# A PEER layer's gate grids kept by pair of expert blocks in DRAM, and the expert stage's first loads issued in the gate stage

## The chip, the cores and the metric

The kernel runs on all 8 cores of one Trainium2 chip. The metric is device time in microseconds (us) of the slowest core. Each core has TensorE (PE, with its weight loads PEld), VectorE (DVE), ScalarE (ACT), GpSimd (POOL) and SyncE (SP), and 16 DMA engines that serve the queues of SyncE (q1), ScalarE (q10) and GpSimd (q0).

## The reference

A two-layer decoder: a gated DeltaNet layer, then an attention layer, each followed by a PEER expert layer. The change is in the first layer's PEER, which every core computes for all 512 tokens:

```python
def block(xb):                                    # xb [512, 1024]
    q = (xb @ w_q).reshape(tb, 8, 2, 128)
    sc = einsum('thpd,hpnd->thpn', q, sub_keys)   # 128 keys in each half
    top_s, top_i = lax.top_k(sc, 16)
    ...                                           # best 16 of the 256 sums, per head
    ids = ...                                     # 128 experts of 16384 per token
    gate = softmax(best_s)
    hid = einsum('td,ted->te', xb, u_tab[ids])
    act = gate * gelu(hid)
    return einsum('te,ted->td', act, v_tab[ids])
```

An expert's number is (first key, second key), 128 x 128.

## The kernel before

The last 128 of the 512 tokens gather their experts' rows by indirect DMA (`DotRows`, `MixRows`: GpSimd fetches 512 KB at a time, VectorE multiplies). The other 384 tokens (`DENSE`) are done densely: the 16384 experts are 128 blocks of 128, for each block TensorE computes x times u (a "hide", 24 matmuls of 384 columns), ScalarE the gelu, VectorE multiplies by a gate that is zero where a token did not choose the expert, and TensorE adds act times v into the output (a "mix", 18 matmuls of 512 columns). Fp32 operands are split in a high and a low part, the high one by ScalarE (`split_u`, `split_v`, `high`), the low one by VectorE.

There are three stages, each a block of programs for the five engines with a barrier behind it:

- `peer_select`: the scores, the top-k, and the first 64 hides, whose gelu results ("u values") go to the DRAM tensor `early`.
- `peer_gates` (name p0g): it builds the gates. 384 tokens are 96 batches of 4, 16 batches to a grid of 64 tokens. For a batch VectorE writes the one-hot tiles `mark`, `hot` and `first`, ScalarE widens `mark` into `second` (`widen`, two batches ahead), TensorE multiplies first by second (L2173, 4 matmuls), and ScalarE copies the result into `grid` (L2211), a tile of 32 KB per partition. After each 16th batch ScalarE issues the grid's 4 MB store to `gates` (L2215). Among it go 28 more hides, one after every fourth batch and four at the end. ScalarE issues each one's store to `early` one block late (`keep`, L2189), and before it overwrites one of the three `gel` tiles it waits for that tile's store. At the end ScalarE waits for all stores.
- `peer_experts` (name p0e): the last 36 hides and the 128 mixes. SyncE issues all loads in the order of the loop over m: u block, u values (`ge`), gates of two blocks (`g_early`, `g_late`), v block. An instruction in a queue goes when those ahead of it have gone.

In DRAM, `gates` is `[P, GRIDS, NKEYS, GRID]` = [128, 6, 128, 64] floats: a grid's store writes 32 KB in one piece for each partition, and the load for two blocks reads 6 pieces of 512 bytes for each partition.

Of the kernel before, what the change touches and what calls it, by code (L numbers as in the profile page):

```python
# [1865 lines left out]


def peer_select(nc, c, name, h, hTh, hTl, w_q, keysT_in, giT, ids, gate, x_last, hid_last, u_tab, uT_tab, early):

# [185 lines left out]

def peer_gates(nc, c, name, h, hTh, hTl, ids, gate, x_last, hid_last, weight, giT, u_tab, uT_tab, gates, early):

# [4 lines left out]
    N = GRIDS * BATCHES  # L2062
    SLOTS, MARKS, WIDEN_AHEAD, BANKS, ROWS = 4, 2, 2, 6, 6
    RAWS, GELS = 3, 3
# [8 lines left out]
    with Stage(nc, name) as s:  # L2073
# [24 lines left out]
        done_part = slice(0, DOTS_EARLY + DOTS_MIDDLE)  # L2098
        rows = lambda ap: ap.rearrange("p k n -> p (k n)")
        assert BATCH * P == BANK  # L2100
        with s.block() as block:
            @block.sync
            def _(sp):
                for n in range(BLOCKS):

                    if n >= RAWS:
                        sp.wait_ge(u_low, n - RAWS + 1)
                    sp.dma_start(rows(u[n % RAWS][:]), uT_tab[EARLY + n]).then_inc(load_u[n % RAWS], 16)

            @block.gpsimd  # L2110
# [68 lines left out]
            def _(act):  # L2179
# [17 lines left out]

                nc.scalar.mul(h[:], h[:], ALPHA).then_inc(scaled, 1)
                for i in range(WIDEN_AHEAD):
# [3 lines left out]
                for i in range(N):  # L2203
                    g, b = i // BATCHES, i % BATCHES
                    if i + WIDEN_AHEAD < N:
                        widen(i + WIDEN_AHEAD)

                    if b == 0 and g >= 2:
                        act.wait_ge(stored[g % 2], 16 * (g // 2))
                    act.wait_ge(spread, i + 1)  # L2210
                    nc.scalar.copy(grid[g % 2][:, :, BATCH * b:BATCH * (b + 1)],  # L2211
                                   bank[i % BANKS][:].rearrange("p t n -> p n t")).then_inc(filled, 1)
                    if b == BATCHES - 1:
                        act.wait_ge(filled, i + 1)
                        act.dma_start(gates[:, g:g + 1, :, :], grid[g % 2][:].unsqueeze(1)).then_inc(stored[g % 2], 16)  # L2215
                    for n in range(first_after[i], first_after[i + 1]):
                        if n:
                            keep(n - 1)
                        act.wait_ge(hid, n + 1)

                        if n >= GELS:
                            act.wait_ge(kept[n % GELS], 16 * (n // GELS))
                        nc.scalar.activation(gel[n % GELS][:], hps[n % 2][:], ACT.Gelu).then_inc(gelued, 1)
                        if n + 2 < BLOCKS:
                            split_u(n + 2)
# [5 lines left out]
                for odd in range(2):  # L2231
                    act.wait_ge(stored[odd], 16 * len(range(odd, GRIDS, 2)))
                act.wait_ge(scaled, 1)


def peer_experts(nc, c, name, hTh, hTl, acc, x_last, ids, gate, hid_last, weight, u_tab, uT_tab, v_tab, gates, early):

# [25 lines left out]
    def block_of(m):  # L2263
        return EARLY + BLOCKS + late_of[m] if m in late_of else early_before[m]

    with Stage(nc, name) as s:
# [3 lines left out]
        uTl = [s.sb(f"uTl{i}", [P, KC, P], F32R) for i in range(2)]  # L2270
        v = [s.sb(f"v{i}", [P, D]) for i in range(RAW_V)]
        vh = [s.sb(f"vh{i}", [P, D], F32R) for i in range(VS)]
        vl = [s.sb(f"vl{i}", [P, D], F32R) for i in range(VS)]
        g_early = [s.sb(f"g_early{i}", [P, GRIDS, 2, GRID]) for i in range(GATES_EARLY)]
        g_late = [s.sb(f"g_late{i}", [P, GRIDS, 2, GRID]) for i in range(GATES_LATE)]
        ge = [s.sb(f"ge{i}", [P, DENSE]) for i in range(RAW_E)]
        gel = [s.sb(f"gel{i}", [P, DENSE]) for i in range(2)]
# [9 lines left out]
        load_u = [s.sem(f"load_u{i}") for i in range(RAW_U)]  # L2287
        v_loaded = [s.sem(f"v_loaded{i}") for i in range(RAW_V)]
        load_g_early = [s.sem(f"load_g_early{i}") for i in range(GATES_EARLY)]
        load_g_late = [s.sem(f"load_g_late{i}") for i in range(GATES_LATE)]  # L2290
        load_e = [s.sem(f"load_e{i}") for i in range(RAW_E)]
        u_high, u_low, v_high, v_low = (s.sem(n) for n in ("u_high", "u_low", "v_high", "v_low"))
# [10 lines left out]
        with s.block() as block:  # L2303
            @block.sync
            def _(sp):
# [196 lines left out]
def peer_layer(nc, c, name, h, w_q, keysT, u_tab, uT_tab, v_tab, gates, early):  # L2502

    with Stage(nc, f"{name}h") as s:
        hTh, hTl = s.sb("hTh", [P, KC, SEQ], F32R), s.sb("hTl", [P, KC, SEQ], F32R)
        x_last = s.sb("x_last", [P, D])
        ids, gate = s.sb("ids", [P, STEPS], U32), s.sb("gate", [P, STEPS])
        hid_last, weight = s.sb("hid_last", [P, STEPS]), s.sb("weight", [P, STEPS])
        with Stage(nc, f"{name}k") as s1:
            giT = s1.sb("giT", [P, 3, DENSE])  # L2510
            peer_select(nc, c, f"{name}s", h, hTh, hTl, w_q, keysT, giT, ids[:], gate[:], x_last[:], hid_last, u_tab, uT_tab, early)
            peer_gates(nc, c, f"{name}g", h, hTh, hTl, ids, gate, x_last[:], hid_last, weight, giT, u_tab, uT_tab, gates, early)
        peer_experts(nc, c, f"{name}e", hTh, hTl, h, x_last[:], ids, gate, hid_last, weight, u_tab, uT_tab, v_tab, gates, early)
# [60 lines left out]
```

## Time and profile before

| | |
|---|---|
| runs | 2626.08, 2668.08, 2467.29 us; median 2626.08 |
| the profiled execution's own time | 2474.91 us |
| its span on the slowest core, core 3 | 2473.2 us |
| spans of the 8 cores | 2436.4 to 2473.2 us |
| gate stage on core 3 | 1050.3 to 1326 us |
| expert stage on core 3 | 1326 to about 2040 us |
| busy over the span: PE, DVE, ACT, POOL | 86%, 63%, 31%, 32% |

The profiled execution is near the lowest of the three runs, and 6% under their median. All times below are microseconds from the start of its span on core 3. A queue's row (SPq, ACTq) gives the time that the issuing engine spent on a DMA's issue, not the transfer.

### The profile page before, as it was taken

Reading aid. Unit: us, or ns where it says so; the run is one execution under the profiler, and the core shown is the slowest. Engines: PE = TensorE matmul, PEld = TensorE weight load, DVE = VectorE, ACT = ScalarE, POOL = GpSimd, SP = SyncE. Lnnn points to the kernel's source line nnn. Section 1 sums busy time; section 2 is a strip of 40 time slices with the busy share of each in tenths; the row PEclk is TensorE's granted clock in tenths of the full one; section 3 lists DMA queues with packets and bytes.
Section 4 is the critical chain, followed back from the end, with each engine's and each line's share of the span. In section 5 each row is a group of like instructions: output and inputs, shape, how many; then the busy total and the mean of one; then the engine's idle time right before and its main releaser. Section 6 shows DMA issues by size and latency. Waiting matters only on the chain. (4 is left out here: it accounts for less than half of the span.)

```text
span 2473.2 us, 29459 instructions; the slowest of 8 cores (2436.4 to 2473.2 us)
## 1 busy us (share of the span) xinstructions
PE 2118.0 (86%) x10899; PEld 1800.7 (73%) x10899; DVE 1561.2 (63%) x3112; ACT 776.4 (31%) x1285; POOL 787.2 (32%) x468
## 2 busy tenths in 40 slices
PE   6998788876999898788995889999999994986685
PEld 5886688865889788788994778887888883556332
DVE  3531755533797477598882768776876774347864
ACT  2233233332223323265551334333333332310100
POOL 2431100022236777632231334332323321001360
PEclk9999999988999999998787999999999997985798
DMA  4330000022225667589987999999999875228896
GB/s 121 97 91 1 2 1 1 1 86 72 83 90 153 199 217 234 163 259 284 285 280 260 309 300 317 323 312 307 318 316 319 282 231 176 108 70 287 299 336 252
DMA packets 208350, 484.93 MB, mean 196 GB/s; under 512 B 16432, under 2 KB 129552, under 8 KB 198992
## 3 DMA queue, kind: packets, MB, share of 16 engines
q1 hardware_dynamic: 147728, 236.87, 30.6%
q0 software_dynamic: 46224, 201.87, 24.7%
q10 hardware_dynamic: 14256, 44.31, 5.3%
q8 instruction: 87, 1.43, 0.2%
q14 instruction: 55, 0.45, 0.1%
HBM read 437.38 MB, written 45.61 MB: 195 GB/s over the span
## 5 line engine op out<-in xcount | busy, mean ns | idle before, releaser
L1856 POOL DMA_INDIRECT p0e_v_rows<-in_v_dram,p0h_ids x128 | 190.0, 1484 | 285.3 <-DVE trunk_h L1864 237.9
L2364 PE MATMUL p0e_ops<-p0e_vh,p0e_acth 128*128 128x512 f32 x768 | 240.9, 395 | 39.6 <-DVE p0e_actl L2457 39.6
L2364 PE MATMUL p0e_ops<-p0e_vl,p0e_acth 128*128 128x512 f32 x768 | 239.6, 393 | 0.0
L2364 PE MATMUL p0e_ops<-p0e_vh,p0e_actl 128*128 128x512 f32 x768 | 239.1, 393 | 0.0
L1815 PE MATMUL p0s_qps<-p0h_hTh,p0s_high 128*128 128x384 f32 x512 | 180.9, 353 | 39.1 <-POOL p0s_low L1932 39.1
L1932 POOL TENSOR_TENSOR p0s_low<-p0s_raw,p0s_high 128x1024 fp32r<-128x1024 f32 x64 | 178.0, 2783 | 105.4 <-ACT p0s_high L2004 105.1
L2387 ACT CAST p0e_vh<-p0e_v 128x1024 fp32r<-128x1024 f32 x128 | 134.3, 1049 | 214.8 <-DMA p0e_v<-in_v_dram 199.4
L2364 PEld LDWEIGHTS p0e_ops<-p0e_vh,p0e_acth 128*128 128x128 f32 x768 | 145.1, 190 | 69.6 <-DVE p0e_vl L2465 39.2
L2465 DVE TENSOR_TENSOR p0e_vl<-p0e_v,p0e_vh 128x1024 fp32r<-128x1024 f32 x128 | 156.1, 1219 | 60.5 <-ACT p0e_vh L2387 60.3
L1815 PE MATMUL p0s_qps<-p0h_hTh,p0s_low 128*128 128x384 f32 x512 | 176.0, 344 | 0.0
L1815 PE MATMUL p0s_qps<-p0h_hTl,p0s_high 128*128 128x384 f32 x512 | 175.8, 343 | 0.0
L2364 PEld LDWEIGHTS p0e_ops<-p0e_vl,p0e_acth 128*128 128x128 f32 x768 | 146.1, 190 | 31.5
L2364 PEld LDWEIGHTS p0e_ops<-p0e_vh,p0e_actl 128*128 128x128 f32 x768 | 145.7, 190 | 31.1
L1864 DVE SCALAR_TENSOR_TENSOR trunk_h<-p0e_v_rows,p0h_weight,trunk_h 128x1024 f32<-128x1024 f32 x128 | 163.6, 1278 | 0.2
L2173 PE MATMUL p0g_bank<-p0g_first,p0g_second 128*128 128x128 f32 x768 | 114.4, 311 | 30.5 <-issue 16.4
L1815 PEld LDWEIGHTS p0s_qps<-p0h_hTh,p0s_high 128*128 128x128 f32 x512 | 99.3, 194 | 51.6 <-POOL p0s_low L1932 51.2
L2173 PEld LDWEIGHTS p0g_bank<-p0g_first,p0g_second 128*128 128x128 f32 x768 | 108.4, 222 | 36.0 <-issue 22.0
L1832 POOL DMA_INDIRECT p0g_u_rows<-in_u_dram,p0h_ids x56 | 77.7, 1387 | 174.8 <-DVE p0g_u_rows L1839 158.9
L1718 POOL DMA_INDIRECT ownp_rows<-in_uv_dram,ownp_ids x44 | 54.8, 1245 | 188.3 <-DVEq L1589 160.4
L1832 POOL DMA_INDIRECT p0e_u_rows<-in_u_dram,p0h_ids x36 | 45.6, 1267 | 212.6 <-DVE p0e_u_rows L1839 207.2
L211 POOL TENSOR_TENSOR gdnp_low<-gdnp_raw,gdnp_high 128x2048 fp32r<-128x2048 f32 x16 | 73.7, 4608 | 123.9 <-ACT gdnp_high L206 123.9
L2020 ACT ACTIVATE p0s_gel<-p0s_qps 128x384 f32<-128x384 f32 x64 | 31.5, 491 | 222.3 <-PE p0s_qps L1815 222.3
(527 smaller groups left out, 5248.8 us busy)
## 6 DMA issues: line engine op xcount, KB each, us to landing
p0e_v<-in_v_dram SPq DMA_DIRECT2D x128, 512.0 KB
p0s_raw<-in_uT_dram SPq DMA_DIRECT2D x64, 512.0 KB
gates<-p0g_grid ACTq DMA_DIRECT2D x6, 4096.0 KB
p0e_u<-in_uT_dram SPq DMA_DIRECT2D x36, 512.0 KB
p0e_ge<-early SPq DMA_DIRECT2D x92, 192.0 KB
p0e_g_early<-gates SPq DMA_DIRECT2D x46, 384.0 KB
gdnp_raw<-in_a_w_in_dram SPq DMA_DIRECT2D x16, 1024.0 KB
p0g_u<-in_uT_dram SPq DMA_DIRECT2D x28, 512.0 KB
```

The costliest lines, as they stand in the source:

```text
L211: self.nc.gpsimd.tensor_tensor(flat(self.low[n % 2][:]), flat(self.raw[n % 2][:]), flat(self.high[n % 2][:]).bitcast(F32), ALU.subtract).t ...
L1718: self.nc.gpsimd.indirect_dma_start(self.rows[i % self.ring], None, self.uv, bass.IndirectOffsetOnAxis(ap=self.ids[:, i:i + 1], axis=0)).t ...
L1815: return self.nc.tensor.matmul(out, w[:, k, :], x[:, k, 0:DENSE], start=(i == 0), stop=(i == self.steps - 1))
L1832: self.nc.gpsimd.indirect_dma_start(self.rows[i % self.ring][:], None, self.u_tab, bass.IndirectOffsetOnAxis(ap=self.ids[:, at:at + 1], ax ...
L1856: self.nc.gpsimd.indirect_dma_start(self.rows[i % self.RING][:], None, self.v_tab, bass.IndirectOffsetOnAxis(ap=self.ids[:, i:i + 1], axis ...
L1864: self.nc.vector.scalar_tensor_tensor(self.acc, self.rows[i % self.RING][:], self.weight[:, i:i + 1], self.acc, ALU.mult, ALU.add).then_in ...
L1932: nc.gpsimd.tensor_tensor(uTl[n % 2], u[n % RAWS].rearrange("p (k n) -> p k n", n=P), uTh[n % 2].bitcast(F32), ALU.subtract).then_inc(u_lo ...
L2020: nc.scalar.activation(gel[n % 2][:], hps[n % 2][:, 0:DENSE], ACT.Gelu).then_inc(gelued, 1)
L2173: last = nc.tensor.matmul(bank[b][:, m, :], second[r][:, m, :], first[r][:, m, :], start=True, stop=True)
L2364: last = nc.tensor.matmul(ops[t][half][:], lhsT[m % ACTS][:, at], rhs[m % VS][:, half * BANK:(half + 1) * BANK], start=(m == 0 and n == 0) ...
L2387: nc.scalar.copy(vh[m % VS][:], v[m % RAW_V][:]).then_inc(v_high, 1)
L2465: nc.vector.tensor_tensor(vl[m % VS][:], v[m % RAW_V][:], f32(vh[m % VS][:]), ALU.subtract).then_inc(v_low, 1)
```

## The change

`gates` becomes [128, 64, 6, 2, 64]: the two blocks that are loaded together lie together for all six grids. A load reads one piece of 3072 bytes for each partition, a grid's store writes 64 pieces of 512 bytes for each partition. The first five grids are still stored by ScalarE, the sixth by SyncE. SyncE also issues, in the gate stage, the loads of the first two v blocks (ahead of the last store), the first two `ge` tiles (behind it) and the first gates tile (when all grids are stored); their tiles are allocated for the whole layer. The scaling of h (128x4096) at the head of the gate stage becomes four pieces inside it. The `first`/`second` tiles go from 4 to 3, the gathered rows' tiles from 6 to 4.

```diff
+class ExpertsAhead:
+    V, E = 2, 2
+    def __init__(self, nc, s, uT_tab, v_tab, early, gates):
...
+        self.v = [s.sb(f"v{i}", [P, D]) for i in range(self.V)]
+        self.ge = [s.sb(f"ge{i}", [P, DENSE]) for i in range(self.E)]
+        self.g = s.sb("g_early0", [P, GRIDS, 2, GRID])
...
+    def load_v(self, sp):
+        for i in range(self.V):
+            sp.dma_start(self.v[i][:], self.v_blocks[i]).then_inc(self.v_loaded[i], 16)
+    def load_early(self, sp):
+        for i in range(self.E):
+            sp.dma_start(self.ge[i][:], self.early[i]).then_inc(self.ge_loaded[i], 16)
+    def load_gates(self, sp):
+        sp.dma_start(self.g[:], self.gates[:, 0, :, :, :]).then_inc(self.g_loaded, 16)
 # peer_gates
-    SLOTS, MARKS, WIDEN_AHEAD, BANKS, ROWS = 4, 2, 2, 6, 6
+    SLOTS, MARKS, WIDEN_AHEAD, BANKS, ROWS = 3, 2, 2, 6, 4
+        in_pairs = lambda ap: ap.rearrange("p (a b) n -> p a b n", b=2)
 # block.sync, behind the loop over the u blocks
+                ahead.load_v(sp)
+                sp.wait_ge(filled, N)
+                last = GRIDS - 1
+                sp.dma_start(gates[:, :, last, :, :], in_pairs(grid[last % 2][:])).then_inc(stored[last % 2], 16)
+                ahead.load_early(sp)
+                for odd in range(2):
+                    sp.wait_ge(stored[odd], 16 * len(range(odd, GRIDS, 2)))
+                ahead.load_gates(sp)
 # block.scalar
-                nc.scalar.mul(h[:], h[:], ALPHA).then_inc(scaled, 1)
                 for i in range(N):
                     g, b = i // BATCHES, i % BATCHES
+                    if b == BATCHES // 2 and g < TT:
+                        nc.scalar.mul(h[:, g, :], h[:, g, :], ALPHA).then_inc(scaled, 1)
-                    if b == BATCHES - 1:
+                    if b == BATCHES - 1 and g + 1 < GRIDS:
                         act.wait_ge(filled, i + 1)
-                        act.dma_start(gates[:, g:g + 1, :, :], grid[g % 2][:].unsqueeze(1)).then_inc(stored[g % 2], 16)
+                        act.dma_start(gates[:, :, g, :, :], in_pairs(grid[g % 2][:])).then_inc(stored[g % 2], 16)
-                act.wait_ge(scaled, 1)
+                act.wait_ge(scaled, TT)
 # peer_experts
-                        sp.dma_start(tiles[pair % depth][:], gates[:, :, block_of(m):block_of(m) + 2, :]).then_inc(loaded[pair % depth], 16)
+                        sp.dma_start(tiles[pair % depth][:], gates[:, block_of(m) // 2, :, :, :]).then_inc(loaded[pair % depth], 16)
-                    if m not in late_of:
+                    if m not in late_of and early_before[m] >= ahead.E:
                         load_early(m)
-                    load_gates(m)
-                    load_v(m)
+                    if m:
+                        load_gates(m)
+                    if m >= ahead.V:
+                        load_v(m)
 # yoco_trunk
-    gates = nc.dram_tensor("gates", [P, GRIDS, NKEYS, GRID], F32).ap()
+    gates = nc.dram_tensor("gates", [P, NKEYS // 2, GRIDS, 2, GRID], F32).ap()
```

SyncE's issues from the last u blocks of the gate stage to the first ones of the expert stage; names before <- are the tile written, after it the source, then the shape of the transfer. Before:

```order
L2108 DMA p0g_u<-in_uT_dram 128x1024 x28
L2101 UNCONDITIONAL_BRANCH
L2304 UNCONDITIONAL_BRANCH
L2310 DMA p0e_u<-in_uT_dram 128x1024
L2335 DMA p0e_ge<-early 128x384
L2322 DMA p0e_g_early<-gates 128x6x128
L2328 DMA p0e_v<-in_v_dram 128x1024
L2335 DMA p0e_ge<-early 128x384
L2328 DMA p0e_v<-in_v_dram 128x1024
L2335 DMA p0e_ge<-early 128x384
```

and now:

```order
L2136 DMA p0g_u<-in_uT_dram 128x1024 x28
L1885 DMA p0h_v<-in_v_dram 128x1024 x2
L2141 DMA gates<-p0g_grid 8192x1x128
L1889 DMA p0h_ge<-early 128x384 x2
L1892 DMA p0h_g_early<-gates 128x768
L2129 UNCONDITIONAL_BRANCH
L2342 UNCONDITIONAL_BRANCH
L2348 DMA p0e_u<-in_uT_dram 128x1024
L2373 DMA p0e_ge<-early 128x384
L2360 DMA p0e_g_early<-gates 128x768
```

Five loads and the last grid's store now stand ahead of the stage's end (the two branches), and a gates load is one piece per partition instead of six. The expert stage's queue begins with the same u block.

ScalarE's instructions around the first grid's store, before:

```order
L2196 CAST p0g_second<-p0g_mark 128x512
L2211 COPY p0g_grid<-p0g_bank 128x128x4
L2215 DMA gates<-p0g_grid 128x8192
L2189 DMA early<-p0g_gel 128x384
L2223 ACTIVATE p0g_gel<-p0g_hps 128x384
```

and now:

```order
L2233 CAST p0g_second<-p0g_mark 128x512
L2249 COPY p0g_grid<-p0g_bank 128x128x4
L2253 DMA gates<-p0g_grid 8192x1x128
L2226 DMA early<-p0g_gel 128x384
L2261 ACTIVATE p0g_gel<-p0g_hps 128x384
```

Nothing changes place here; the store is 8192 pieces of 128 floats instead of 128 of 8192, and a store of u values is queued directly behind it.

## Rows read from the trace of the kernel before

**Rows 1.** Stretches of core 3: length; busy PE, PEld, DVE, ACT, POOL; clock; DMA share; GB/s.

```profile
1050.00:1294.00 244.00, 218.97 (x1330) 213.69 (x1331) 219.48 (x415) 141.09 (x241) 76.56 (x55) 0.83 0.88 277
1294.00:1330.00 36.00, 21.42 (x111) 20.78 (x110) 10.80 (x16) 5.44 (x9) 3.68 (x5) 0.87 0.61 219
1330.00:1400.00 70.00, 47.32 (x196) 39.48 (x197) 35.97 (x48) 18.29 (x26) 21.53 (x18) 0.82 0.95 303
1400.00:1700.00 300.00, 288.03 (x1339) 248.16 (x1339) 217.26 (x279) 101.52 (x148) 104.93 (x73) 0.98 0.98 314
1700.00:2040.00 340.00, 338.12 (x1581) 291.37 (x1580) 253.57 (x312) 121.88 (x172) 106.57 (x71) 1.00 0.91 294
```

**Rows 2.** Waits, gate stage, 1050 to 1294 us: total, times, longest.

```profile
ACT p0g_gel L2223 <- DMA early<-p0g_gel: 29.7, 5, 8.0
...
DVE p0g_mark L2135 <- ACT p0g_second L2196: 15.9, 11, 3.9
...
DVE p0g_u_rows L1839 <- DMA p0g_u_rows<-in_u_dram,p0h_ids: 3.0, 2, 2.7
```

**Rows 3.** Timeline of ScalarE from the first grid's store: start, length, what, [idle before].

```profile
1094.52 0.33 ACTq L2215 DMA_DIRECT2D gates<-p0g_grid  x1
...
1120.51 0.49 ACT L2223 ACTIVATE p0g_gel<-p0g_hps 128x384 f32<-128x384 f32 x1 [7.99 <-DMA early<-p0g_gel]
```

**Rows 4.** Timeline of VectorE behind that wait of ScalarE.

```profile
1122.51 0.42 DVE L2135 TENSOR_TENSOR p0g_mark<-p0g_keys,p0g_picks 128x512 bf16<-128x512 bf16 x1 [3.89 <-ACT p0g_second L2196]
```

**Rows 5.** Timeline of TensorE behind that wait of ScalarE.

```profile
1122.58 1.83 PE L2173 MATMUL p0g_bank<-p0g_first,p0g_second 128*128 128x128 f32 x7 [8.10 <-issue]
```

**Rows 6.** DMA queues, 1050 to 1324 us: packets, MB, share of 16 engines (q10: ScalarE's).

```profile
q10 hardware_dynamic: 4752, 30.48, 34.0%
```

**Rows 7.** DMA queues, 1324 to 2041 us (q1: SyncE's, q0: GpSimd's).

```profile
q1 hardware_dynamic: 87040, 129.26, 56.6%
q0 software_dynamic: 23616, 85.99, 37.0%
```

**Rows 8.** Timeline of SyncE's DMA issues at the start of the expert stage.

```profile
1326.23 0.33 SPq L2310 DMA_DIRECT2D p0e_u<-in_uT_dram  x1
...
1333.44 3.77 SPq L2328 DMA_DIRECT2D p0e_v<-in_v_dram  x1
...
1347.33 2.86 SPq L2322 DMA_DIRECT2D p0e_g_early<-gates  x1
1350.23 9.96 SPq L2328 DMA_DIRECT2D p0e_v<-in_v_dram  x1
```

**Rows 9.** Every DMA issue of two lines: ns least/median/most, first and last start us.

```profile
L2215 ACTq DMA_DIRECT2D gates<-p0g_grid x6: 326/327/327, 1094.5 to 1293.1; - x6
...
L2328 SPq DMA_DIRECT2D p0e_v<-in_v_dram x128: 327/772/10848, 1327.8 to 2024.4; - x128
```

**Rows 10.** Timeline of ScalarE from the last grid's store into the expert stage.

```profile
1293.08 0.33 ACTq L2215 DMA_DIRECT2D gates<-p0g_grid  x1
...
1313.68 0.49 ACT L2223 ACTIVATE p0g_gel<-p0g_hps 128x384 f32<-128x384 f32 x1 [11.46 <-DMA early<-p0g_gel]
...
1330.64 1.04 ACT L2380 CAST p0e_uTh<-p0e_u 128x1024 fp32r<-128x1024 f32 x1 [6.67 <-DMA p0e_u<-in_uT_dram]
1339.67 1.04 ACT L2387 CAST p0e_vh<-p0e_v 128x1024 fp32r<-128x1024 f32 x1 [7.98 <-DMA p0e_v<-in_v_dram]
```

**Rows 11.** Timeline of TensorE: its first product of the expert stage.

```profile
1342.59 0.76 PE L2364 MATMUL p0e_ops<-p0e_vh,p0e_acth 128*128 128x512 f32 x1 [19.83 <-DVE p0e_actl L2457]
```

**Rows 12.** TensorE's waits, 1300 to 2050 us: total, times, longest.

```profile
PE p0e_ops L2364 <- DVE p0e_actl L2457: 39.6, 6, 19.8
...
PE p0e_hps L1815 <- DVE p0e_uTl L2461: 4.1, 2, 2.2
```

**Rows 13.** Timeline of ScalarE at the head of the gate stage.

```profile
1050.34 3.62 ACT L2198 ACTIVATE trunk_h<-trunk_h 128x4096 f32<-128x4096 f32 x1 [5.21 <-PEq L72]
...
1055.28 1.05 ACT L2185 CAST p0g_uTh<-p0g_u 128x1024 fp32r<-128x1024 f32 x1 [0.22 <-DMA p0g_u<-in_uT_dram]
```

More of the change, by code:

```diff
@@ L1865, in mix @@
                                             ALU.mult, ALU.add).then_inc(self.used, 1)
+class ExpertsAhead:
+    V, E = 2, 2
+    def __init__(self, nc, s, uT_tab, v_tab, early, gates):
+        self.nc, self.early, self.gates = nc, early, gates
+        self.v_blocks = v_tab.rearrange("(b p) d -> b p d", p=P)
+        self.v = [s.sb(f"v{i}", [P, D]) for i in range(self.V)]
+        self.ge = [s.sb(f"ge{i}", [P, DENSE]) for i in range(self.E)]
+        self.g = s.sb("g_early0", [P, GRIDS, 2, GRID])
+        self.v_loaded = [s.sem(f"v_loaded{i}") for i in range(self.V)]
+        self.ge_loaded = [s.sem(f"ge_loaded{i}") for i in range(self.E)]
+        self.g_loaded = s.sem("g_early0_loaded")
+    def load_v(self, sp):
[6 more added lines that the diff above has]
+        sp.dma_start(self.g[:], self.gates[:, 0, :, :, :]).then_inc(self.g_loaded, 16)
 def peer_select(nc, c, name, h, hTh, hTl, w_q, keysT_in, giT, ids, gate, x_last, hid_last, u_tab, uT_tab, early):
@@ L2053, in _, with peer_gates @@
                 dve.wait_ge(dots.dotted, DOTS_EARLY)
-def peer_gates(nc, c, name, h, hTh, hTl, ids, gate, x_last, hid_last, weight, giT, u_tab, uT_tab, gates, early):
+def peer_gates(nc, c, name, h, hTh, hTl, ids, gate, x_last, hid_last, weight, giT, u_tab, uT_tab, gates, early, ahead):
     BATCH = 4
@@ L2232, in _, with peer_experts @@
                     act.wait_ge(stored[odd], 16 * len(range(odd, GRIDS, 2)))
-                act.wait_ge(scaled, 1)
-def peer_experts(nc, c, name, hTh, hTl, acc, x_last, ids, gate, hid_last, weight, u_tab, uT_tab, v_tab, gates, early):
+                act.wait_ge(scaled, TT)
+def peer_experts(nc, c, name, hTh, hTl, acc, x_last, ids, gate, hid_last, weight, u_tab, uT_tab, v_tab, gates, early, ahead):
     VS, ACTS = 4, 4
@@ L2270, in peer_experts @@
         uTl = [s.sb(f"uTl{i}", [P, KC, P], F32R) for i in range(2)]
-        v = [s.sb(f"v{i}", [P, D]) for i in range(RAW_V)]
+        v = ahead.v + [s.sb(f"v{i}", [P, D]) for i in range(ahead.V, RAW_V)]
         vh = [s.sb(f"vh{i}", [P, D], F32R) for i in range(VS)]
         vl = [s.sb(f"vl{i}", [P, D], F32R) for i in range(VS)]
-        g_early = [s.sb(f"g_early{i}", [P, GRIDS, 2, GRID]) for i in range(GATES_EARLY)]
+        g_early = [ahead.g] + [s.sb(f"g_early{i}", [P, GRIDS, 2, GRID]) for i in range(1, GATES_EARLY)]
         g_late = [s.sb(f"g_late{i}", [P, GRIDS, 2, GRID]) for i in range(GATES_LATE)]
-        ge = [s.sb(f"ge{i}", [P, DENSE]) for i in range(RAW_E)]
+        ge = ahead.ge + [s.sb(f"ge{i}", [P, DENSE]) for i in range(ahead.E, RAW_E)]
         gel = [s.sb(f"gel{i}", [P, DENSE]) for i in range(2)]
@@ L2287, in peer_experts @@
         load_u = [s.sem(f"load_u{i}") for i in range(RAW_U)]
-        v_loaded = [s.sem(f"v_loaded{i}") for i in range(RAW_V)]
-        load_g_early = [s.sem(f"load_g_early{i}") for i in range(GATES_EARLY)]
+        v_loaded = ahead.v_loaded + [s.sem(f"v_loaded{i}") for i in range(ahead.V, RAW_V)]
+        load_g_early = [ahead.g_loaded] + [s.sem(f"load_g_early{i}") for i in range(1, GATES_EARLY)]
         load_g_late = [s.sem(f"load_g_late{i}") for i in range(GATES_LATE)]
-        load_e = [s.sem(f"load_e{i}") for i in range(RAW_E)]
+        load_e = ahead.ge_loaded + [s.sem(f"load_e{i}") for i in range(ahead.E, RAW_E)]
         u_high, u_low, v_high, v_low = (s.sem(n) for n in ("u_high", "u_low", "v_high", "v_low"))
@@ L2508, in peer_layer @@
         hid_last, weight = s.sb("hid_last", [P, STEPS]), s.sb("weight", [P, STEPS])
+        ahead = ExpertsAhead(nc, s, uT_tab, v_tab, early, gates)
         with Stage(nc, f"{name}k") as s1:
@@ L2511, in peer_layer @@
             peer_select(nc, c, f"{name}s", h, hTh, hTl, w_q, keysT, giT, ids[:], gate[:], x_last[:], hid_last, u_tab, uT_tab, early)
-            peer_gates(nc, c, f"{name}g", h, hTh, hTl, ids, gate, x_last[:], hid_last, weight, giT, u_tab, uT_tab, gates, early)
-        peer_experts(nc, c, f"{name}e", hTh, hTl, h, x_last[:], ids, gate, hid_last, weight, u_tab, uT_tab, v_tab, gates, early)
+            peer_gates(nc, c, f"{name}g", h, hTh, hTl, ids, gate, x_last[:], hid_last, weight, giT, u_tab, uT_tab, gates, early, ahead)
+        peer_experts(nc, c, f"{name}e", hTh, hTl, h, x_last[:], ids, gate, hid_last, weight, u_tab, uT_tab, v_tab, gates, early, ahead)
 def yoco_trunk(nc, x, positions, a_w_in, a_conv_w, a_a_log, a_dt_bias, a_norm_g, a_w_out, kv_w_a, kv_norm_g,
```

## The prediction

> **What bounds the kernel now.** I read the stretches of core 3 first [rows 1]. In the gate stage, 1050 to 1294, VectorE is busy 219.5 of 244 us and TensorE 219.0: both are nearly full, and each needs ScalarE between two batches. The DMA engines are at 0.88. From 1294 to 1330, the end of the gate stage and the way into the next, TensorE has 21.4 us of work, and in the 70 us behind it 47.3. From 1400 to 2040 it is busy 626 of 640 us: the expert stage is TensorE's once it runs, though the DMA engines stand at 0.91 to 0.98. So the places where time can be won or lost are the gate stage, where whatever stops ScalarE stops two full engines, and the seam.
>
> The waits say who is late [rows 2]: in the gate stage ScalarE waits 29.7 us, five times, for stores of u values, and VectorE 15.9 us for ScalarE's widened tile. The timeline shows one such case: the first grid's store is issued at 1094.5 in 0.33 us, and the u values queued behind it have landed only by 1120.5, 26 us later [rows 3]. ScalarE stood still for 8.0 us; behind it VectorE stood 3.9 us [rows 4] and TensorE 8.1 [rows 5]. This is the price list for stops of ScalarE: VectorE has some 4 us of work ready, TensorE none.
>
> **The new layout, stores.** The DMA time first. In the gate stage ScalarE's queue took 34.0% of 274 us, 93.2 us, for 30.48 MB: 3.06 us per MB, 12.8 us for a grid of 4.19 MB [rows 6]. No store of 512-byte pieces is in the trace; the nearest rows are the gates loads of the expert stage, 25.2 MB in 512-byte pieces. GpSimd's queue, all pieces of 4096 bytes, took 37.0% of 717 us for 85.99 MB, 3.085 us per MB; SyncE's took 56.6%, 405.8 us, for 129.26 MB [rows 7]. Of these 104.1 MB are v, u and u values, at 3.085 us 321.0 us; 84.8 are left for the 25.2 MB, 3.37 us per MB. So a grid's store in 512-byte pieces takes 14.1 us of the engines, 1.3 more than now; five of them 7 us, in a stage where the engines have 12% free. By itself that is nothing. A write in small pieces could cost up to twice this, 28 us, which I keep for the range.
>
> One page speaks against this half of the change: the Trainium skill, "DMA: Bandwidth & Descriptors", "Why small descriptors are slow (HBM only)", counts about 3 cycles over the beats of 32 bytes for each piece, which makes 19 for 512 bytes against 131 for 4096, 16% more per byte. An estimate by that page would be 14.9 us for the store where the row says 14.1.
>
> What I take to matter is the count. A store had 128 pieces and now has 8192, and ScalarE issues it. The trace has no DMA of nearly so many pieces, but it shows an issuing engine held up: at the head of the expert stage SyncE hands over 2304 pieces within 7 us, from 1326.2 on, then the issue of one v block takes 3.8 us, and at 1350.2, behind a gates load of 768 pieces, 9.96 us [rows 8], where such an issue otherwise takes 0.33 (the least of 128; the longest is 10.8) [rows 9]. So about 2000 pieces can be ahead of the engines, and what is more must wait at the issuing engine. For 8192 pieces that is three quarters of the time in which the store drains. That time: 14.1 us, the traffic that is under way when it is issued (two gathers and a u block, 1.57 MB, 4.8 us) and some 2 us to start, 21 us; three quarters are 16. The ends: 0.3 us, as now [rows 9], if the queue takes the whole list, and 0.75 x 35 = 26 with writes at twice the price. I take 16, because the held issues of rows 8 are of the same kind. Queued behind the issue on ScalarE are the store of u values, the gelu, the next u split and the next widened tile, and for these VectorE and TensorE wait. By rows 4 and 5 a stop of 16 us costs VectorE 12 and TensorE 16; with both 90% busy I take 14. Five stores: **+70**. What goes in exchange: when ScalarE is free again the store is nearly through, so the 29.7 us of waits for u values go. Of VectorE's 15.9 us [rows 2] I count 14 back: **-14**. The gate stage: +56.
>
> **Its head.** The scaling of h, 3.6 us, stood ahead of everything on ScalarE. The u split behind it waited for its load until 1055.3 in any case [rows 13]: nothing gained. The four pieces, 0.9 us each, lie in grids where ScalarE is busy 141 of 244 us [rows 1]: nothing lost; uncovered they would be 3.6.
>
> **Fewer tiles.** VectorE waited 3.0 us for gathered rows with 6 tiles [rows 2]. With 4 a gather still has two blocks of time, 2 x 10 us. A slot less lets VectorE run one batch less ahead of TensorE, but it is as full as TensorE and seldom ahead. Both 0; 5 in the range.
>
> **The seam.** From the last grid (store issued at 1293.1) to the first product of the next stage (1342.6) are 49.5 us [rows 10, 11]. In it ScalarE waits 11.5 us for u values queued behind the grid's store. Now SyncE issues that store, behind a u block and two v blocks, 1.57 MB or 4.8 us; with 14.1 for itself and the last gathers, 2.1 MB or 6.4 us, and 2 to start it lands 27 us after the last copy. The four last hides are on ScalarE's queue and done before that, so this store now ends the stage, where the chain of u values did. Then 2 us for the barrier, 4.4 for the late u block, which is loaded as now (1326.2 to 1330.6, [rows 8, 10]), and the splits. ScalarE no longer waits 8.0 us for v [rows 10]; u split, u low, gating, v low and act low are some 5 us. Together 27 + 2 + 4.4 + 5 = 38.4: **-11**, between -4 and -18.
>
> **The expert stage.** Besides that first wait of 19.8 us TensorE waits 39.6 - 19.8 + 4.1 = 23.9 us [rows 12], nearly all while the stage fills, with the DMA engines at 0.95 [rows 1]. There are now 1.84 MB fewer to load in it (two v, two u-value tiles, one gates tile), 5.7 us at 3.085, and a gates load holds SyncE with 128 pieces instead of 768. In the whole stage the loads cost 25.2 x (3.37 - 3.085) = 7 us less, hidden under TensorE. I take 10 of the 23.9 back: **-10**, between 0 and -24.
>
> **The sum.** 2474.9 + 56 - 11 - 10 = 2510 us, 1.4% over the profiled execution's own time. That execution is within 0.3% of the lowest of the three runs, 2467.29; the median of the three, 2626.08, is 6% higher, and my numbers are not for such a run. 2% is about what a measurement of this kernel can tell from no change: 2425 and 2524.
>
> **Rivals.** First: the queue takes the 8192 pieces and ScalarE goes on. For it: the issue of a whole grid takes 0.33 us now [rows 9], and a gates load of 768 pieces is handed over in 2.9 us even when the queue is full [rows 8]. Against it: that issue had 128 pieces, and the v block behind the 768 was held 10 us. Then the stores cost 1.3 us each, and the waits for u values grow by as much: +7. 2475 + 7 - 11 - 10 = 2461, and 2444 if the expert stage gives all it can.
>
> Second, slower by more than 2%: the store drains slower than its bytes say. Its pieces are now 8 times smaller than those of the gathers and u blocks, which were 8 times smaller than the store's. If the engines take turns between queues by pieces, the store waits for the others' instead of holding them up. A store that takes 35 us holds ScalarE 26 and costs 24; five 120, less 14: 2475 + 106 - 21 = 2560. It decides from 17 us lost per store. Against it: once ScalarE stands still the others' traffic ends within 5 us, and the engines are the store's alone. The Trainium skill, same page, "Queues, rings and completion order", has the engines go round between queues packet by packet, which is the rule for this.
>
> Third, the change misses its aim: the filling of the expert stage is bound by v and the gathers, not by gates, and nothing of the 10 us comes back. 2475 + 56 - 11 = 2520.
>
> **How the numbers follow.** ScalarE held as I have it, with the third rival as its upper part: 0.53, 2485 to 2540. The first rival 0.27, 2440 to 2470. The second 0.17, 2540 to 2600. 0.03 for more than 2% faster by something not seen. The range from 2450 to 2570 leaves out about 2 in 10. Slower by over 2%: 0.17 and a fifth of 0.53, 0.27. Faster by over 2%: 0.04, since even all gains with no hold come to -35 us or 1.4%. Within 2%: 0.69.
>
> **What would show it.** The rows of ScalarE's grid issues: five of 12 to 20 us instead of 0.33, each with TensorE idle for as long, and the gate stage 50 us longer. If they read under 3 us, the first rival holds. SyncE's own issue of the last grid would be as long. The waits for u values should be gone from the gate stage. From the last grid's store to the first product: some 38 us. In the expert stage: TensorE's waits behind the first one down from 24 to about 14, and SyncE's longest v issue shorter. I am wrong above all if the hold is not there, or if VectorE and TensorE have more work stored up than rows 4 and 5 say.

## The result: 2.7% slower, and the profile after

| | before | after |
|---|---|---|
| undisturbed runs, us | 2467.29, 2483.53 | 2539.41, 2539.67, 2540.04 |
| ratio after/before, 95% interval | | 1.0273 [1.0235, 1.0311] |
| the profiled execution's span, slowest core | 2473.2 | 2538.3 (core 7) |

In the other runs (2626 and 2668 us before, 2675 after) a die ran at a lower clock; they are left out. The forecast was 2510, inside a range that reached to 2570.

The slowest core's span grew by 65 us, the mean of the eight cores' spans by 71.9 (2453.4 to 2525.3); before, the cores lay further apart. The means say where it went. The gate stage is counted from the first copy into a grid to the last, the seam from there to the first product of the expert stage, the expert stage from its first product to its last, and the rest from there to the end of the span. What lies ahead of the gate stage is 1.4 us shorter.

| us | gate stage | seam | expert stage | the rest |
|---|---|---|---|---|
| before | 222.1 | 51.4 | 703.9 | 419.1 |
| after | 305.1 | 46.1 | 695.3 | 423.3 |
| difference | +83.0 | -5.3 | -8.6 | +4.2 |
| forecast | +56 | -11 | -10 | 0 |

The stretches of core 7 after, with the columns of [rows 1]: length, busy PE, PEld, DVE, ACT, POOL, clock, DMA share, GB/s.

```profile
1050.00:1370.00 320.00, 205.03 (x1329) 199.19 (x1330) 215.46 (x411) 144.12 (x244) 68.86 (x51) 0.82 0.70 206
1370.00:1406.00 36.00, 21.66 (x113) 20.70 (x111) 13.88 (x21) 5.55 (x9) 7.23 (x7) 0.83 0.99 298
1406.00:1476.00 70.00, 56.36 (x240) 47.38 (x241) 44.30 (x57) 23.07 (x33) 27.73 (x23) 0.87 1.00 321
1476.00:1776.00 300.00, 293.90 (x1376) 251.98 (x1375) 228.17 (x291) 105.03 (x154) 99.66 (x77) 1.00 0.99 323
```

The gate stage has the same work as in [rows 1], 215 us of VectorE's and 205 of TensorE's, but takes 320 us instead of 244. It isn't short of transfers (the DMA share fell from 0.88 to 0.70), and TensorE's granted clock is as before (0.82 against 0.83). In the 70 us behind the seam TensorE does 56.4 us of work where it did 47.3.

The waits of the gate stage after, core 7, 1050 to 1360 us: total, times, longest.

```profile
PE p0g_bank L2210 <- issue: 103.0, 16, 20.5
ACT p0g_gel L2261 <- issue: 101.8, 5, 21.2
DVE p0g_mark L2172 <- ACT p0g_second L2233: 81.4, 5, 17.1
DVE p0g_first L2181 <- PE p0g_bank L2210: 15.4, 9, 3.4
DVE p0g_u_rows L1839 <- DMA p0g_u_rows<-in_u_dram,p0h_ids: 2.8, 2, 2.3
```

The wait for stores of u values that led [rows 2] with 29.7 us is gone. In its place stand five stops of ScalarE, 101.8 us, and VectorE's wait for the widened tile is 81.4 us instead of 15.9. "Issue" means that no semaphore kept ScalarE: it was busy handing over a DMA. The timeline from the first grid's store shows which (start, length, what, [idle before]):

```profile
1094.95 0.60 ACTq L2253 DMA_DIRECT2D gates<-p0g_grid  x1
1095.59 19.65 ACTq L2226 DMA_DIRECT2D early<-p0g_gel  x1
1115.35 0.49 ACT L2261 ACTIVATE p0g_gel<-p0g_hps 128x384 f32<-128x384 f32 x1 [20.43 <-issue]
1117.35 0.43 DVE L2172 TENSOR_TENSOR p0g_mark<-p0g_keys,p0g_picks 128x512 bf16<-128x512 bf16 x1 [16.32 <-ACT p0g_second L2233]
1117.39 0.28 PEld L2210 LDWEIGHTS p0g_bank<-p0g_first,p0g_second 128*128 128x128 f32 x1 [20.69 <-issue]
1117.42 0.55 PE L2210 MATMUL p0g_bank<-p0g_first,p0g_second 128*128 128x128 f32 x1 [20.53 <-issue]
```

The store of 8192 pieces is itself handed over in 0.60 us. The next DMA of the same queue, 128 pieces of u values, takes 19.65 us, and gelu, u split and widened tile stand behind it. VectorE loses 16.3 us to that and TensorE 20.5: by the price list of [rows 4, 5], VectorE has some 4 us stored up and TensorE nothing. All DMA issues of three lines after (ns least, median, most; first and last start), and the landing of the five grid stores:

```profile
L2226 ACTq DMA_DIRECT2D early<-p0g_gel x28: 321/326/20500, 1075.8 to 1394.9; - x28
...
L2253 ACTq DMA_DIRECT2D gates<-p0g_grid x5: 520/535/596, 1095.0 to 1317.4; - x5
...
DMA to landing us min/median/max: 22.8/22.9/23.7
...
L1889 SPq DMA_DIRECT2D p0h_ge<-early x2: 432/14168/27904, 1372.6 to 1400.5; - x2
```

The last row is the same hold on SyncE: its next DMA behind the last store took 27.9 us. The queues' rows, 1050 to 1403 us (packets, MB, share of 16 engines):

```profile
q10 hardware_dynamic: 45072, 26.48, 26.6%
```

26.6% of 353 us are 93.9 us for 26.48 MB, 3.54 us per MB against 3.06 in [rows 6], or 14.9 us for a grid. The sum had 14.1. The 3 cycles for each piece that the Trainium skill states ("DMA: Bandwidth & Descriptors", "Why small descriptors are slow (HBM only)") gave the prediction's second estimate, 14.9, and the trace agrees with it. The stops of 20 us are longer than the engines' time.

SyncE, ScalarE and TensorE in the seam, core 7 (answers to [rows 10, 11]):

```profile
1371.89 0.63 SPq L2141 DMA_DIRECT2D gates<-p0g_grid  x1
...
1403.20 0.32 SPq L1892 DMA_DIRECT2D p0h_g_early<-gates  x1
1404.47 0.34 SPq L2348 DMA_DIRECT2D p0e_u<-in_uT_dram  x1
1409.22 1.05 ACT L2421 CAST p0e_uTh<-p0e_u 128x1024 fp32r<-128x1024 f32 x1 [13.67 <-DMA p0e_u<-in_uT_dram]
1410.17 1.04 ACT L2428 CAST p0e_vh<-p0h_v 128x1024 fp32r<-128x1024 f32 x1
1413.74 0.76 PE L2405 MATMUL p0e_ops<-p0e_vh,p0e_acth 128*128 128x512 f32 x1 [19.41 <-DVE p0e_actl L2498]
```

The v split no longer waits (8.0 us in [rows 10]). The last copy into the grid began at 1368.7, but SyncE issued the store only at 1371.9, behind its last u load and two v blocks. It lands 31.2 us later, and only then does the stage end. TensorE's waits from 1340 to 2120 us (answer to [rows 12]):

```profile
PE p0e_ops L2405 <- DVE p0e_actl L2498: 25.6, 5, 19.4
...
PE p0e_hps L1815 <- DVE p0e_uTl L2502: 7.7, 5, 2.2
```

Behind the first wait 25.6 - 19.4 + 7.7 = 13.9 us are left of 23.9; the forecast said about 14.

### The profile page after: what moved, and what is told of

It is laid out like the page before. It is cut to its first block and busy times, and to the rows that moved or that the text cites. A ratio compares the mean times of both kernels' runs of the same rounds, so it can differ in the third digit from the quotient of the medians.

```text
span 2538.3 us, 29478 instructions; the slowest of 8 cores (2509.4 to 2538.3 us)
## 1 busy us (share of the span) xinstructions
PE 2107.3 (83%) x10899; PEld 1785.7 (70%) x10899; DVE 1571.2 (62%) x3112; ACT 781.9 (31%) x1288; POOL 787.0 (31%) x468
## 3 DMA queue, kind: packets, MB, share of 16 engines
q1 hardware_dynamic: 114976, 241.07, 29.7%
## 5 line engine op out<-in xcount | busy, mean ns | idle before, releaser
L1856 POOL DMA_INDIRECT p0e_v_rows<-in_v_dram,p0h_ids x128 | 195.9, 1531 | 294.4 <-DVE trunk_h L1864 258.0
L2405 PE MATMUL p0e_ops<-p0e_vh,p0e_acth 128*128 128x512 f32 x768 | 239.9, 394 | 25.6 <-DVE p0e_actl L2498 25.6
L2210 PEld LDWEIGHTS p0g_bank<-p0g_first,p0g_second 128*128 128x128 f32 x768 | 103.2, 211 | 124.3 <-issue 102.8
L1815 PE MATMUL p0e_hps<-p0h_hTh,p0e_uTh 128*128 128x384 f32 x288 | 97.3, 338 | 7.8 <-DVE p0e_uTl L2502 7.7
L2506 DVE TENSOR_TENSOR p0e_vl<-p0h_v,p0e_vh 128x1024 fp32r<-128x1024 f32 x64 | 78.2, 1222 | 41.0 <-ACT p0e_vh L2428 41.0
L1747 PE MATMUL ownp_turned<-ownp_rows,ownp_weighted 128*128 128x512 f32 x176 | 86.0, 643 | 18.6 <-DVE ownp_weighted L1739 18.5
L2506 DVE TENSOR_TENSOR p0e_vl<-p0e_v,p0e_vh 128x1024 fp32r<-128x1024 f32 x64 | 78.2, 1221 | 35.3 <-ACT p0e_vh L2428 35.3
## 6 DMA issues: line engine op xcount, KB each, us to landing
gates<-p0g_grid ACTq DMA_DIRECT2D x5, 4096.0 KB, 22.9
```

The costliest lines, as they stand in the source:

```text
L1747: last = self.nc.tensor.matmul(self.sums[half], self.weighted[i % self.FOLDS][:], v, start=(i == 0), stop=(i == self.steps - 1))
L1815: return self.nc.tensor.matmul(out, w[:, k, :], x[:, k, 0:DENSE], start=(i == 0), stop=(i == self.steps - 1))
L1856: self.nc.gpsimd.indirect_dma_start(self.rows[i % self.RING][:], None, self.v_tab, bass.IndirectOffsetOnAxis(ap=self.ids[:, i:i + 1], axis ...
L2210: last = nc.tensor.matmul(bank[b][:, m, :], second[r][:, m, :], first[r][:, m, :], start=True, stop=True)
L2405: last = nc.tensor.matmul(ops[t][half][:], lhsT[m % ACTS][:, at], rhs[m % VS][:, half * BANK:(half + 1) * BANK], start=(m == 0 and n == 0) ...
L2506: nc.vector.tensor_tensor(vl[m % VS][:], v[m % RAW_V][:], f32(vh[m % VS][:]), ALU.subtract).then_inc(v_low, 1)
```

## The experiments

Two questions were open: what exactly costs 83 us in the gate stage, and what the smaller gains are owed to. Line numbers shift between kernels. All stage figures below are means over the eight cores of one execution, and each ratio is against the kernel before.

**The store's neighbour moved to another queue.** The hold needs something queued behind the store on ScalarE. Here SyncE stores the u values, up to four blocks late; the layout and everything else is as in the changed kernel.

```diff
# block.sync, in the loop over u blocks
+                    if n >= KEEP_BEHIND:
+                        keep(sp, n - KEEP_BEHIND)
...
# block.scalar
-                        if n:
-                            keep(n - 1)
```

> The changed kernel, with the 28 stores of u values of the gate stage issued by SyncE instead of ScalarE; ScalarE issues only the five grid stores, so no DMA of its own stands behind one for a grid's time. Theory Q (a DMA of 8192 pieces keeps its queue for some 20 us, and only the next DMA of the same issuing engine is held): ScalarE is held nowhere, the gate stage from first to last grid copy falls from about 305 to 220-240 us, the ratio to the kernel before is 0.99 to 1.00. Theory W (writes in 512-byte pieces, or the fewer tiles, slow the gate stage as such): the stage stays above 285 us and the ratio above 1.02.

Measured: 0.9917 [0.9884, 0.995], gate stage 222.7 us. Each grid store is still 8192 pieces. ScalarE's five issues on core 5 of this kernel, and their landing:

```profile
L2261 ACTq DMA_DIRECT2D gates<-p0g_grid x5: 520/525/3753, 1090.5 to 1251.1; - x5
...
DMA to landing us min/median/max: 34.1/37.4/48.1
```

With nothing behind the store, ScalarE's next instruction is a gelu, and it goes on at once. The 83 us were the hold and what followed from it, not the bytes or the pieces as such. The store now lands after 37 us instead of 23, with the other queues' traffic going on beside it. That is about the time from one grid to the next, so the second store meets the first: its own issue takes 3.75 us. ScalarE also waits 12.3 us, twice, for a free grid:

```profile
ACT p0g_grid L2257 <- DMA gates<-p0g_grid: 12.3, 2, 6.2
```

**The grid store moved to SyncE.** The other way round: all six grids are stored by SyncE, and ScalarE keeps the u values.

```diff
+                    for g in range(GRIDS - 1):
+                        if n == first_after[BATCHES * (g + 1)] - 1 + RAWS:
+                            store(sp, g)
...
-                        act.dma_start(gates[:, :, g, :, :], in_pairs(grid[g % 2][:])).then_inc(stored[g % 2], 16)
```

> The changed kernel, with all six grids stored by SyncE, among its u-block loads; the u values stay with ScalarE. Theory Q: now SyncE is held some 20 us behind each of five stores, and the u block behind it comes late; with three u tiles most of that is covered, ScalarE waits for u blocks 0 to 8 us per grid, the stage takes 225 to 260 us, ratio 0.99 to 1.01. Theory W: above 285 us as before, ratio above 1.02.

Measured: 1.01 [1.0052, 1.0148], gate stage 267.5, longer than the 260 expected at most. The hold goes with the store. SyncE's load of a u block is now what stands behind it, and ScalarE waits for u instead. SyncE's u loads in this kernel:

```profile
L2141 SPq DMA_DIRECT2D p0g_u<-in_uT_dram x28: 327/429/23449, 1071.2 to 1340.2; - x28
```

and ScalarE's wait for them (total, times, longest):

```profile
ACT p0g_uTh L2227 <- DMA p0g_u<-in_uT_dram: 46.6, 7, 14.8
```

Three u tiles in flight cover some of a hold of 18 to 23 us, not all.

**The layout undone, and the layout alone.** The first keeps the rest of the change with the old `gates` tensor; the second is the kernel before with the new one.

```diff
-    gates = nc.dram_tensor("gates", [P, NKEYS // 2, GRIDS, 2, GRID], F32).ap()
+    gates = nc.dram_tensor("gates", [P, GRIDS, NKEYS, GRID], F32).ap()
```

> The changed kernel with the gates in DRAM as before (a grid's store 128 pieces of 32 KB, a load 6 pieces of 512 bytes per partition); loads ahead, fewer tiles, pieces of the scaling and the last store by SyncE stay. Theory Q: gate stage back to 215-235 us, seam from last copy to first product 40-46 us, ratio 0.99 to 1.00. If the fewer tiles cost much of the 83 us, the stage stays above 260. The expert stage tells what the layout gives there: 695 us as in the changed kernel if it gives nothing, 700-704 if the 9 us came from it.

> The kernel before with the new layout alone: all six stores in 512-byte pieces by ScalarE, no loads ahead, tiles as before. Theory Q: five holds of 20 us, gate stage 290-305 us, and a sixth hold behind the last grid, where gelus of the last four blocks wait for it: seam 55-70 us instead of 51. Ratio 1.03 to 1.045. Theory of the fewer tiles: stage below 260 and ratio below 1.02.

| us | gate stage | seam | expert stage | ratio |
|---|---|---|---|---|
| before | 222.1 | 51.4 | 703.9 | |
| old layout, rest of the change | 235.9 | 50.1 | 705.4 | 1.0035 [0.999, 1.008] |
| new layout alone | 294.7 | 55.0 | 691.1 | 1.0251 [1.02, 1.0301] |
| both (the change) | 305.1 | 46.1 | 695.3 | 1.0273 [1.0235, 1.0311] |

The layout alone makes nearly the whole loss, +72.6 in the gate stage. Its ratio, 1.0251, is under the 1.03 expected, and the old layout's seam, 50.1, above the 46.

The seams don't price the five loads ahead. Under the new layout the rest of the change shortens the seam by 8.9 us, but the layout-only kernel has a sixth hold there, behind the last grid, that the change moves to SyncE (here on core 4):

```profile
1360.97 19.15 ACTq L2189 DMA_DIRECT2D early<-p0g_gel  x1
```

The expert stage follows the layout: 691.1 and 695.3 with loads in pieces of 3072 bytes, 703.9 and 705.4 with 512, with the loads ahead or without. In this pair the layout gives 12.8 us. Over all the kernels here with 3072-byte loads the stage is 691.1 to 699.8 without the loads ahead (704.7 with two cores at a lower clock, see the best mixture) and 692.1 to 700.0 with them, and with 512-byte loads 703.9 to 710.4, so the size is less sure than the cause.

The rest of the change, the fewer tiles in it, costs +13.8 in the gate stage under the old layout and +10.4 under the new one. In the old layout, by the waits, it is the gathered rows' tiles that are missed: VectorE waits 13.5 to 34.5 us for them, core by core, where [rows 2] had 3.0. The wait on core 1 of that kernel:

```profile
DVE p0g_u_rows L1839 <- DMA p0g_u_rows<-in_u_dram,p0h_ids: 32.1, 12, 9.9
```

**How the hold is made up.** Is it a price for each piece, the bytes alone, or the drain until few pieces are left? Two kernels give a grid 4096 pieces of 1024 bytes and 2048 of 2048 bytes, by laying 4 or 8 blocks together; a pair's load then reads pieces of 512 bytes again. One execution of each.

```diff
-        in_pairs = lambda ap: ap.rearrange("p (a b) n -> p a b n", b=2)
+        in_pairs = lambda ap: ap.rearrange("p (a b) n -> p a b n", b=4)
...
+    gates = nc.dram_tensor("gates", [P, NKEYS // 4, GRIDS, 4, GRID], F32).ap()
```

> The changed kernel with four blocks together in DRAM: a grid's store is 4096 pieces of 1024 bytes, a load for two blocks again 6 pieces of 512 bytes per partition. Theory P (what holds the next DMA is the writing out of the pieces' list, 19.7 us for 8192 pieces, 2.4 ns each): the hold is 9.9 us. Theory B (it is the transfer's bytes): it stays near 20 us. Theory F (about 2000 pieces fit ahead of the engines, what is more is held while the store drains): 20 x (1 - 2000/4096), 10 us. P and F part in the next run. Gate stage 305 - 5 x 10 = 255 us; expert stage back to 703 us, since the loads are as before.

> The changed kernel with eight blocks together: 2048 pieces of 2048 bytes a store. Theory P: hold 4.9 us. Theory F: none, 0.3 us. Theory B: near 20 us. Gate stage 230-240 us by P or F, above 290 by B.

| pieces of a grid | next DMA held, us | store lands, us (median of ScalarE's) | gate stage | one time (median before, same chip) |
|---|---|---|---|---|
| 8192 (the change) | 19.2 to 20.5 | 22.9 | 305.1 | |
| 4096 | 15.7 to 17.0 | 22.5 | 284.7 | 2535.9 (2481.2) |
| 2048 | 11.6 to 13.7, the last 3.8 | 21.3 | 252.2 | 2507.0 (2481.2) |
| 128 (old layout) | 0.4 | 19.0 | 235.9 | |

The first hold with 4096 and with 2048 pieces:

```profile
1096.22 16.94 ACTq L2226 DMA_DIRECT2D early<-p0g_gel  x1
```

```profile
1097.01 13.73 ACTq L2226 DMA_DIRECT2D early<-p0g_gel  x1
```

The landing of the first three is nearly the same, 21 to 23 us. A price for each piece would have halved the hold twice (9.9 and 4.9 us), the bytes alone would have left it at 20, and 2000 pieces ahead of the engines, the prediction's own number, would have given 10 and 0.3. None of the three fits. The packets, MB and share of 16 engines that ScalarE's queue had between the first store's issue and the end of the hold behind it, with 8192 (1094.95 to 1115.24 us), 4096 (1095.59 to 1113.16) and 2048 pieces (1096.37 to 1110.74):

```profile
q10 hardware_dynamic: 7522, 3.85, 71.1%
...
q10 hardware_dynamic: 2528, 2.59, 55.7%
...
q10 hardware_dynamic: 1034, 2.12, 53.2%
```

So the hold is a drain, and 670, 1568 and 1014 pieces were still to be moved when it ended. Over ScalarE's five stores it was 600 to 1080, 1260 to 1640 and 930 to 1720. The queue holds several hundred to some 1700 pieces ahead of the engines, not one fixed number; what sets it stays open, and these packets don't tell the 16 engines apart. With 4096 and 2048 pieces the expert stage is 710.4 and 710.3 us, where 703 was expected.

**The u values first.** Would it do to issue the u values ahead of the grid's store?

```diff
+                        keep(first_after[i] - 1)
                         act.wait_ge(filled, i + 1)
                         act.dma_start(gates[:, :, g, :, :], in_pairs(grid[g % 2][:])).then_inc(stored[g % 2], 16)
...
-                        if n:
+                        if n and not (b == BATCHES - 1 and g + 1 < GRIDS):
```

> The changed kernel, with ScalarE's store of u values that stood directly behind each of the five grid stores issued directly ahead of it; the next DMA of ScalarE's queue then comes one block, 8 to 10 us, later. If a store's pieces hold the next DMA of their queue until few are left, some 20 us after the store's issue, the held issue is now 10 to 12 us long, on the next block's u values, and the gate stage 45 us shorter: 255 to 265 us. If the hold belonged to the store itself, nothing moves: 305 us.

Measured in one execution: 2530.4 us (median before 2478.6 on that chip), gate stage 291.6, which neither theory had. ScalarE's queue at the first grid:

```profile
1096.39 0.33 ACTq L2226 DMA_DIRECT2D early<-p0g_gel  x1
...
1097.56 0.60 ACTq L2254 DMA_DIRECT2D gates<-p0g_grid  x1
...
1105.41 18.73 ACTq L2226 DMA_DIRECT2D early<-p0g_gel  x1
```

The next u values come 7.8 us later and are still held 18.7. At 7.8 us the store has hardly drained, here (1608 packets of the queue, some of them u values) or in the changed kernel (1638). The work done in those 7.8 us has issued more gathers, and in the 18.7 us of the hold GpSimd's queue moves 2.10 MB and the store drains at 319 packets per us; in the changed kernel, in the 12.4 us from that age to the end of its hold, it was 1.05 MB and 473 per us. The store lands after 30.0 us. Here as in the first experiment the store of small pieces loses turns, as it should by the Trainium skill, which has the engines go round between queues packet by packet ("DMA: Bandwidth & Descriptors", "Queues, rings and completion order"): 22.9 us when the rest stands, 37.4 when it runs. So my second rival's mechanism is real, but not its price: it works when nothing is held, and then it costs little.

**Fewer tiles, apart.** The layout-only kernel with one of the two numbers changed.

```diff
-    SLOTS, MARKS, WIDEN_AHEAD, BANKS, ROWS = 4, 2, 2, 6, 6
+    SLOTS, MARKS, WIDEN_AHEAD, BANKS, ROWS = 3, 2, 2, 6, 6
```

> The run with the new layout alone, with 3 first/second tiles instead of 4 (rows' tiles stay 6). The changed kernel's gate stage is 305 us and the layout's alone 295. If the missing tile of first/second makes the 10 us, this one shows 302 to 306 and waits of VectorE's first for TensorE of some 15 us; if the rows' tiles make it, 293 to 297.

> The same, with 4 tiles of gathered rows instead of 6 and first/second at 4: 293 to 297 us if the rows' tiles cost nothing, 302 to 306 if they make the 10 us, then with waits of VectorE for gathered rows of over 10 us.

Against 294.7: with 3 slots 304.0 us, with 4 tiles of rows (ROWS 4) 299.0, which neither expectation had. One execution each, but the slot's wait is one that the layout-only kernel doesn't show, and that the changed kernel does (15.4 us, above):

```profile
DVE p0g_first L2144 <- PE p0g_bank L2173: 17.4, 10, 3.7
```

I read it so: behind each stop TensorE restarts late, and a fourth slot lets VectorE go one batch further meanwhile. The 4 us of ROWS are too near to what one execution can tell, and VectorE's wait for gathered rows there is 4.5 us, not over 10.

**The best mixture.** The kernel before, 4 slots and 6 row tiles, nothing ahead, with the new layout and the u values stored by SyncE, grids by ScalarE.

```diff
-                        act.dma_start(gates[:, g:g + 1, :, :], grid[g % 2][:].unsqueeze(1)).then_inc(stored[g % 2], 16)
+                        act.dma_start(gates[:, :, g, :, :], grid[g % 2][:].rearrange("p (a b) n -> p a b n", b=2)).then_inc(stored[g % 2], 16)
...
+                        keep(sp, n - KEEP_BEHIND)
```

> The kernel before with the new layout and the u values stored by SyncE; no loads ahead, tiles as before (4 and 6), all six grids stored by ScalarE, which issues no other DMA in the stage. If the fewer tiles cost the changed kernel 10 us in the gate stage, that stage is 208-216 us here against 223 with them (both with the u values on SyncE); the seam without loads ahead is 50-55 us against 48; expert stage 691 us. Ratio 0.985 to 0.995. If the tiles cost nothing the stage is 220 us and the ratio 0.992 to 1.0.

Measured: 0.9911 [0.9877, 0.9945]; gate stage 223.8, seam 45.6, expert stage 704.7. The gate stage I had expected at 208 to 216 isn't there: with the tiles given back it is as long as the first experiment's 222.7. But ScalarE isn't free here either. The stores come 36 to 44 us apart and meet each other, as on core 3:

```profile
1154.72 6.51 ACTq L2221 DMA_DIRECT2D gates<-p0g_grid  x1
```

On that core such stops add up to 17.6 us and the waits for a free grid to 7.6; on the others they are 0 to 10.6 and 7.9 to 15.2. So what the tiles are worth without stops this kernel can't tell. The seam and the expert stage are spoilt by two cores whose clock in the expert stage was 0.95; on the other six (0.99 to 1.00) they are 43.2 and 699.8, where 50 to 55 and 691 were expected. As a whole the kernel equals the first experiment's within the intervals, so loads ahead, last store by SyncE and fewer tiles together are worth nothing that can be measured once the hold is gone.

**The last grid by ScalarE, and another load ahead.** Both start from the first experiment. One gives the last grid back to ScalarE; the other loads the first late u block ahead in place of the second v block.

```diff
-                    if b == BATCHES - 1 and g + 1 < GRIDS:
+                    if b == BATCHES - 1:
```

```diff
-    V, E = 2, 2
+    V, E = 1, 2
...
+        sp.dma_start(self.u[:].rearrange("p k n -> p (k n)"), self.uT_tab[EARLY + BLOCKS]).then_inc(self.u_loaded, 16)
```

> The run with the u values on SyncE, with the last grid stored by ScalarE too: SyncE's u values and loads ahead no longer stand behind 8192 pieces. Where the last store's hold still lies on the way into the expert stage (one wait of 15.5 us for u values there), the seam falls from 48 to 40-45 us, ratio 0.987 to 0.99; if the landing of that store alone sets the end of the stage, the seam stays 46-48 and the ratio is 0.99 to 0.995.

> The run with the u values on SyncE, and in place of the second v block the first late u block is loaded ahead in the gate stage. In the seam ScalarE waits for this u block, 4 us of it behind the barrier. If it is on the path, the seam falls from 48 to 43-44 us, ratio 0.986 to 0.992; if the first gates tile or the second v block takes its place as what is late, the seam stays 46-48 and the ratio is 0.99 to 0.995.

Measured: 0.9972 [0.9945, 0.9999], seam 48.7 against 48.0: the seam is where it was expected if the landing of the last store ends the stage (46 to 48), not shorter, so who issues that store decides nothing that shows. And 0.998 [0.993, 1.003], where 0.986 to 0.992 was expected: the seam falls from 48.0 to 43.6 us as expected, and the expert stage pays it back, 700.0 against 692.1. A v block is missing while it fills; that this is the reason isn't shown. Neither beats the first experiment.

## Why the prediction was wrong, step by step

- **The store's DMA time** was right: 14.1 us forecast, 14.9 by the queue's row.
- **The hold of ScalarE** was right in kind and in count, with the same engines waiting. Its place was not: I looked for it on the store's own issue, which reads 0.52 to 0.60 us, and by my own sign ("If they read under 3 us, the first rival holds") that would have spoken for no hold at all. It is on the DMA behind the store.
- **Its size is the step that failed:** "So about 2000 pieces can be ahead of the engines ... For 8192 pieces that is three quarters of the time in which the store drains". At the end of the hold 600 to 1080 pieces are left, so the hold is nearly the whole drain, 19.2 to 20.5 us instead of 16. The 2304 pieces that I read from [rows 8] are what SyncE handed over, not what stood ahead. The packets that its queue moved in those 7.2 us (1326.23 to 1333.44):

```profile
q1 hardware_dynamic: 771, 0.98, 54.8%
```

  That leaves some 1500. The drain itself, forecast 21, was 22.9.
- **Its cost per store:** I had 14, between VectorE's 12 and TensorE's 16. In the first hold they lost 16.3 and 20.5. Mean of the eight cores, VectorE's wait for the widened tile is 77.2 us, 15.4 for each of the five; the sum had 70.
- **What goes in exchange** (-14): ScalarE's 29.7 us went, but the 15.9 us of VectorE, of which I counted 14 back, are core 3's. The mean of that wait over the eight cores was 7.5 before, so no more could come back.
- **Fewer tiles, put at 0:** +10.4 under the new layout, +13.8 under the old, by pairs of kernels that differ in the loads ahead too; 3 slots alone gave +9.3 in one execution. The forecast had 5 only in its range. I had reasoned from a steady stage, and the slot is missed after stops. VectorE's wait for a slot is 16.0 us in the mean, and none before. With 7 for the holds and 6.5 less given back this makes 29.7 us, near the 27 that the gate stage was over the forecast.
- **The seam:** -5.3 instead of -11. The store set the end, as said, but it was issued 2.6 us after the last copy had ended and landed 31.2 us later, 33.8 together, not 27.
- **The expert stage:** -8.6 against -10, and TensorE's later waits 13.9 us against 14. The number is close by luck: I counted mostly the loads ahead, and the stage is short with the new layout whether they are there or not, and not with the old one.
- **The rest**, +4.2, isn't explained. No experiment was made for it, and the first one has some of it too (422.1 against 419.1).

Of the rivals the first (the queue takes it all) is refuted by the hold. The second had the wrong mechanism for this kernel: 35 us of drain come only where nothing is held. The third (nothing comes back in the expert stage) is refuted by the 8.6 us. By size the result lies between my case and the second rival.

## What to carry to other kernels

When a DMA gets many more pieces, look at what is queued behind it on the issuing engine, not at the DMA's own issue: here 19.7 us, five times, behind an issue of 0.6 us. Put nothing that another engine waits for behind such a store; moving 28 small stores to the other queue was worth 3.6% of the time before (1.0273 to 0.9917). And large stores on one queue hold each other, when the next comes before the last has drained. When an engine is stopped, buffers that seemed spare are not: count them in the state that the change makes.

## What the runs showed that I had not expected

- The next DMA of a queue is held, not the large one: 19.7 us behind 8192 pieces, 16.9 behind 4096, 13.7 behind 2048, at most 1.9 behind 128 (the longest of 28 in the kernel before).
- The hold ends when 600 to 1080 of 8192 pieces are still to be moved, 1260 to 1640 of 4096, 930 to 1720 of 2048.
- A 4.19 MB store lands 21 to 23 us after its issue with 512, 1024 or 2048 bytes to a piece (medians 22.9, 22.5, 21.3), when the core's other traffic dries up beside it. With 32768 bytes to a piece it took 19.0 with the traffic going on.
- The same store of 512-byte pieces takes 37.4 us (34.1 to 48.1) beside that traffic.
